# The last token's table rows gathered as two halves, each with its own signal, on eight cores

## The diff under test

For the last token of layer 1 alone, the table is seen as one of 32768 rows of 4 KB, and two indirect DMAs are issued in place of one, each of 128 rows of 4 KB: the first with indices 2i, into the first half of the slot, the second with indices 2i+1, into the second half. The first signals the slot's usual semaphore, on which `dot` waits; the second signals `last_v`, on which `combine` now waits as well. The doubled indices are made by two small VectorE operations after the twelfth token of layer 1.

```diff
+        halves = sb("halves", [P, 2], U32)
...
                     e.wait_ge(S[before[0]], before[1])
+                    if n == NT + TOK - 1:
+
+                        e.wait_ge(S["halved"], 1)
+                        by_half = uv[layer].rearrange("n (h d) -> (n h) d", h=2)
+                        for h in range(2):
+                            g.indirect_dma_start(ring[slot][:, h * D:(h + 1) * D], None, by_half,
+                                                 bass.IndirectOffsetOnAxis(ap=halves[:, h:h + 1], axis=0))\
+                                .then_inc(S["last_v" if h else f"gathered{slot}"], 16)
+                        continue
...
                 e.wait_ge(S["coef"], n + 1)
+                if n == NT + TOK - 1:
+
+                    e.wait_ge(S["last_v"], 16)
...
+                elif t == TOPK_PARTS + 1:
+                    group, col = group_of(1, TOK - 1)
+                    for h in range(2):
+                        ch.inc(ts(halves[:, h:h + 1], index[:, group, col:col + 1], 2.0, float(h), ALU.mult, ALU.add))
+                    ch.wait()
+                    e.nop().then_inc(S["halved"], 1)
```

## The program it belongs to

```python
eid = jnp.take_along_axis(cid, pos, axis=-1).reshape(PEER_CHUNK, PEER_HEADS * PEER_TOPK)
g = jax.nn.softmax(top, axis=-1).reshape(PEER_CHUNK, PEER_HEADS * PEER_TOPK)
u = jnp.take(u_tab, eid, axis=0)
a = jax.nn.gelu(jnp.einsum('cd,ced->ce', xc, u), approximate=False)
coef = (g * a.astype(jnp.float32)).astype(xc.dtype)
return jnp.einsum('ce,ced->cd', coef, jnp.take(v_tab, eid, axis=0))
```

## The kernel as it stood

| what | us |
|---|---|
| time, median of 3 runs | 514.72 (513.51 to 516.91) |
| the profiled execution: its own time | 504.16 |
| the profiled execution: span of its slowest core, core 5 | 502.4 |
| spans of the eight cores | 495.5 to 502.4 |
| busy over the span: TensorE matmuls | 368.3 |
| busy over the span: VectorE | 189.2 |
| busy over the span: ScalarE | 92.5 |
| busy over the span: GpSimd | 66.9 |

### Its profile

How to read it: one execution, slowest core, us unless ns; L and a number is a source line. 1 busy time by engine, 2 the same in 40 slices (tenths; PEclk the granted TensorE clock), 3 DMA queues, 4 the chain that set the end, 5 groups by cost and what they waited for, 6 DMA issues and landing times.

```text
span 502.4 us, 5202 instructions; the slowest of 8 cores (495.5 to 502.4 us)
## 1 busy us (share of the span) xinstructions
PE 368.3 (73%) x1972; PEld 136.4 (27%) x1972; DVE 189.2 (38%) x486; ACT 92.5 (18%) x238; POOL 66.9 (13%) x86
## 2 busy tenths in 40 slices
PE   2857999997978688168758577699575367777775
PEld 1303474632443223012112121222332122222221
DVE  0254113332010327266538643302126475533333
ACT  3200111223221121013111411200013013111111
POOL 3000000000000002122332321000000322233220
PEclk9956989999787798557795967589959655555555
DMA  8999999999999989999999999899997599999994
GB/s 220 343 334 338 334 342 337 329 335 338 323 339 344 338 253 335 341 341 344 334 339 339 339 343 315 258 331 346 329 339 292 175 307 338 342 339 344 336 343 164
DMA packets 23101, 160.72 MB, mean 320 GB/s; under 512 B 2564, under 2 KB 3076, under 8 KB 4132
## 3 DMA queue, kind: packets, MB, share of 16 engines
q1 hardware_dynamic: 13572, 91.18, 54.3%
q0 software_dynamic: 9504, 69.21, 40.5%
HBM read 160.25 MB, written 0.13 MB: 319 GB/s over the span
## 4 chain that ended last, share of the span: by engine, by line
DMA 39%; PE 38%; issue 13%; DVE 6%; ACT 2%; SPq 1%; POOL 0%; POOLq 0%; ACTq 0%; DVEq 0%
DMA ring<-uv,index 30%; PE PS L493 9%; DMA ring<-mod_t 8%; PE PS L746 5%; PE PS L472 5%; PE PS L539 3%; DVE ring L1221 3%; PE PS L629 1%; PE PS L599 1%; PE PS L735 1%; SPq L361 1%; PE PS L655 1%; ACT coef L952 1%; PE PS L654 1%; PE PS L556 1%
## 5 line engine op out<-in xcount | busy, mean ns | idle before, releaser
L746 PE MATMUL PS<-ring,coef 128*32 128x256 f32 (+1 forms) x392 | 84.9, 702 | 77.2 <-ACT coef L952 76.9
L1221 DVE CUSTOM_DVE_ANT_0 ring<-ring,PS 128x1024 f32<-128x1024 f32 x66 | 80.6, 1222 | 109.4 <-DMA ring<-uv,index 98.5
L445 POOL DMA_INDIRECT ring<-uv,index x66 | 62.0, 939 | 418.6 <-DVE index L1171 278.3
L472 PE MATMUL PS<-ring,scol 128*32 128x512 f32 (+1 forms) x448 | 57.4, 637 | 18.5 <-DMA ring<-mod_t 18.5
L735 PE MATMUL PS<-x_rows,pick_row 98*128 98x512 f32 x132 | 69.6, 624 | 0.0
L948 ACT ACTIVATE gelus<-dots 128x1 f32<-128x1 f32 x66 | 13.4, 203 | 180.4 <-DVE dots L1221 180.4
L735 PEld LDWEIGHTS PS<-x_rows,pick_row 98*128 98x128 f32 x132 | 29.0, 273 | 63.8 <-issue 60.4
L746 PEld LDWEIGHTS PS<-ring,coef 128*32 128x32 f32 (+1 forms) x392 | 12.4, 136 | 119.7 <-ACT coef L952 119.0
L472 PEld LDWEIGHTS PS<-ring,scol 128*32 128x32 f32 x448 | 13.1, 120 | 52.0 <-DMA ring<-mod_t 31.5
L493 PE MATMUL PS<-big,xf 128*34 128x512 f32 x96 | 23.4, 652 | 1.5 <-DVE xf L1143 1.5
L952 ACT ACTIVATE coef<-gelus,gateT 128x1 f32<-128x1 f32 x66 | 19.5, 295 | 2.3 <-ACT gelus L948 0.2
(11 more groups left out here) (228 smaller groups left out, 345.2 us busy)
## 6 DMA issues: line engine op xcount, KB each, us to landing
ring<-mod_t SPq DMA_DIRECT2D x48, 1024.0 KB, 15.9
big<-cin_t SPq DMA_DIRECT2D x12, 1024.0 KB, 16.3
ring<-wq_t SPq DMA_DIRECT2D x8, 1024.0 KB, 16.3
ring<-win_t SPq DMA_DIRECT2D x4, 1024.0 KB, 32.8
ring<-wout_t SPq DMA_DIRECT2D x4, 1024.0 KB, 19.5
ring<-cout_t SPq DMA_DIRECT2D x4, 1024.0 KB, 25.7
big<-xa_in SPq DMA_DIRECT2D x4, 576.0 KB, 8.8
big<-qb_w SPq DMA_DIRECT2D x1, 1152.0 KB, 31.2
```

The lines of the kernel that those rows point to most:

```text
L445: g.indirect_dma_start(ring[slot][:], None, uv[layer], bass.IndirectOffsetOnAxis(ap=index[:, group, col:col + 1], axis=0))\
L472: ins = mm(PS[g * MODW:(g + 1) * MODW, 3, 0:n], s, w[:, i, g, :], start=c == 0, stop=c == NC - 1)
L746: ins = mm(PS[rows_ * h:rows_ * h + count, 2, 0:cols], band[:, NT - 1 - t:NT - 1 - t + count], ring[TOKEN_AT[n][0]][:, D + h * cols:D + (h ...
L1221: v_.tensor_tensor_reduce(out=first, in0=first, in1=PS[:, b:b + 2, :].rearrange("p b t -> p (b t)"), scale=1.0, scalar=0.0, op0=ALU.mult, ...
```

## On the chip

The kernel now needs 0.64% less time.

| | kernel before | changed kernel |
|---|---|---|
| time, median of 6 runs, us | 514.12 (505.69 to 516.91) | 507.64 (502.03 to 517.25) |
| the profiled execution: its own time, us | 504.16 | 502.58 |
| the profiled execution: slowest core's span, us | 502.4 | 500.8 |
| mean of its eight cores' spans, us | 499.2 | 497.4 |
| ratio of the times | 1 | 0.9936, 95% interval 0.9907 to 0.9964 |

In part of the executions some cores are granted a lower TensorE clock (about 0.69 to 0.72 in the mean, in place of 0.725 and above), most of them take 10 us or more longer, and the ratio is made without the executions that could be told by that. It is the mean of three times of the changed kernel (502.58, 502.03 and 503.14 us) over that of two of the kernel before (505.98 and 505.69 us). It says 3.3 us less, within 1%, and its interval excludes the 0.9 us forecast.

The account below looks back on a forecast made before the run. It took the gathers to bound the kernel, with only the way after the last landing open to shortening. Removing 1.2 us and adding 0.3 us for smaller packets gave -0.9 us, hence 513.8 us, range 511.8 to 516.0.

Parts of the forecast that it names:

- What bounds the end: Last token's tail: gathers bound it; only the 1.90 us from last landing to last combine can be shortened.
- Removed, 1.2 us: Last dot: starts when the first half lands, 1.23 us early at about 494.95, with VectorE just free.
- The price of two gathers: Last token's gather: 256 packets of half the size in place of 128 land 0.3 us later, an estimate without a row.
- The second issue hidden: GpSimd, near 486.3: the added second issue of 0.94 us is hidden, as the queue is full.
- The total: Whole kernel: 513.8 us, range 511.8 to 516.0, with chance 0.96 of staying within 1%.
- The size of the change: Whole kernel: 0.9 us less, 0.2%, below the 3.4 us by which the runs of before differ.

Follow-up runs that it names:

- the first timing: The changed kernel (last token's gather split in two) against the kernel before: medians 507.64 us against 514.12 us, ratio 0.9936.
- the eight profiles: Kernel before twice, changed kernel three times, and one each of side parts only, dot waiting for both halves, earlier spread: 206.9 to 219.0 us to first dot.

## Review

### Why the prediction was right about the tail and wrong about the time

**Main cause.** The last dot (VectorE's sum over the `u` half) no longer waits for the whole megabyte of the last token: it starts once the first half has landed, and the second half lands while it runs or just behind it, 0.7 to 1.2 us before the last combine needs it. The way from the dot of the last token but one to the last combine fell from 4.52 us to 3.53 us, mean of eight cores: 0.99 us. With the dot made to wait for both halves, and all else of the change kept, it was 4.81 us. Of the measured ratio of 0.9936, which is 3.3 us, the 0.99 us are the only part that an experiment shows to belong to the change.

**What bounds the end: right.** The forecast said that the gathers bound the end and that only the 1.90 us between the last landing and the last combine can be shortened. That way stayed 1.90 to 1.91 us in every kernel; it now begins earlier.

**Removed, 1.2 us, less 0.3 us for smaller packets, 0.9 us in sum: right in size, in part by luck.** Measured were 0.99 us. The forecast let the first half land half a landing's distance (1.23 us) early, with VectorE just free. The halving itself held: where the landings are recorded, the first half came 1.26 to 1.28 us after the landing before it (three cores; 1.54 us on a fourth), and the second 1.24 to 1.26 us after the first. But in four of eight cores something else was last: TensorE spreads the last token (copies it to all partitions, an input of the dot) only after the combine of the last token but two, and the dot stood 0.55 to 0.60 us for it. With that spread moved one place forward no core waited for it, and where the landings were close the two dots stood 1.25 to 1.27 us apart instead of 1.78 to 1.82 us; the mean of the eight cores did not fall with it (3.48 us), as the first half came later on other cores, on one 2.39 us between the dots. In two cores the dot followed the one before it at once. So the step that was missed, the wait for the spread, is 0.3 us in the mean of the eight cores (four waits of 0.55 to 0.60 us), which is about what the forecast had put at smaller packets without a row for it; the two misses cancel, and that the sum came within 0.1 us of the measured 0.99 us is luck as far as these two terms go.

The forecast had checked VectorE and the combine, and not the spread, which was hidden before because the landing came later still. The core that it read would not have shown it. There the last spread ended at 494.77 us, ahead of the 494.95 us at which the first half was expected:

```profile
493.55 1.22 PE L735 MATMUL PS<-x_rows,pick_row 98*128 98x512 f32 x2
```

On core 6 of the same execution of the kernel before the last two dots start at 493.59 and 496.04 us, half of that way is over at 494.82 us, and the spread ends only at 495.24 us:

```profile
493.59 1.22 DVE L1221 CUSTOM_DVE_ANT_0 ring<-ring,PS 128x1024 f32<-128x1024 f32 x1 [1.25 <-DMA ring<-uv,index]
...
494.02 1.22 PE L735 MATMUL PS<-x_rows,pick_row 98*128 98x512 f32 x2
...
496.04 1.22 DVE L1221 CUSTOM_DVE_ANT_0 ring<-ring,PS 128x1024 f32<-128x1024 f32 x1 [1.22 <-DMA ring<-uv,index]
```

Read from all cores, the rows of before had the wait in them.

**The price of two gathers, 0.3 us of later landing by guess: not shown.** With the dot waiting for both halves the last two dots were 2.91 us apart in the mean of eight cores, against 2.61 us with one gather. Of these 0.3 us, 0.1 us lie behind the landing: VectorE, which has one more wait there, started 0.11 to 0.12 us after the second half had landed, in place of 0.02 us (that the added wait is the reason was not tested; in the changed kernel, where the dot waits for the first half alone, it is 0.02 to 0.03 us). The landings themselves were 2.81 us apart in the mean, against 2.61 us, and the 0.2 us that are left are not clear of the scatter, as single cores differ by 0.4 us and the mean of eight by 0.15 us. The closest landings of any core were 2.46 us apart, against 2.45 us in the kernel before. The Trainium skill, "DMA: Bandwidth & Descriptors", section "Why small descriptors are slow (HBM only)", puts a fixed few cycles and 32 bytes of metadata on each packet, which for packets of 4 KB in place of 8 KB would be, as an estimate from that page, one to two per cent of the transfer, under 0.05 us of 2.5 us. The closest landings agree with that.

**The second issue hidden: right.** It came 1.20 us after the first on the slowest core, 0.94 us long, with older gathers in the queue, and in all eight cores the last combine waited for its coefficients and not for the second half. The two added VectorE operations took 0.15 us each, near 434 us, some 50 us ahead of the two gathers.

**The total, 513.8 us with a range from 511.8 to 516.0: wrong.** The step that failed is the last one, which subtracted 0.9 us from the median of three runs, 514.72 us, and took their 3.4 us as the scatter. The profiled execution of the same kernel, at 504.16 us, stood in the table 10 us lower and was not used. Three more runs of the kernel before gave 505.98 and 505.69 us beside 514.81 us: there are two groups, and a median falls in one or the other or between. The changed kernel's runs do the same, 502.03 to 503.14 us and 512.14 to 517.25 us, and its median of 507.64 us is the middle between the groups. So the mechanism was sized rightly, but the level from which it was subtracted was that of one group, and 507.64 us lies below the range because three of the changed kernel's six runs fell into the other. A range for the time had to hold both.

**The size of the change: 0.9 us forecast, 3.3 us by the ratio.** The interval excludes the forecast. The ratio rests on three times of the changed kernel, 502.58 us in the mean, and two of the kernel before, 505.84 us; with that kernel's profiled execution (504.16 us) as a third it would be 2.7 us. The interval also is too narrow for this kernel: on another chip the kernel before, against itself, gave 1.0094 with an interval from 1.0039 to 1.0149. The changed kernel, timed twice more, gave 1.008 and 1.001. The mean span of the dies whose four cores all had a mean clock of 0.725 or more, a measure chosen after the runs, was 0.7 us less than before in the last of these, with a standard error of 0.5 us for the difference, and 1.55 us less in the one ahead of it, with 0.7 us; both fit 1.0 us, and 3.3 us is more than two standard errors off. With the side parts of the change alone (the doubled indices and the wait for them, one gather) the same measure differs by less than 0.1 us from the kernel before, with a standard error of 0.5 us, so they hold no gain of 2 us. That the surplus of 2.3 us in the first timing is scatter is argued from these and not shown: the spans by core of those runs of before are not on record.

**What scatters.** The time up to the first dot of layer 0 was 206.9 to 219.0 us in the eight profiles, ahead of anything that the change touches. It follows the granted clock. In those eight executions 24 of the 64 cores had a clock of 0.81 from 85 to 110 us, and they reached the first dot at 219.5 to 225.6 us; the other 40 had 1.00 there and reached it at 203.8 to 212.3 us. No core had 0.81 in the profiled executions of the first timing, 504.16 and 502.58 us.

### What to carry to other kernels

A gather whose two halves have different readers can be split for its last use alone: the gain is the dot's share of the tail, here 1.0 us, once, and it is only as large as the next releaser allows, so list every input of the instruction that is to start early, and look at it in all cores and not in the slowest alone. When a gain of 0.2% is forecast, read it from the stage in all cores and not from the total; time the unchanged kernel against itself first, as its own ratio here strayed by 0.9%. When the profiled execution lies 10 us from the median, the range has to hold both groups of runs. And a term put in without a row, here 0.3 us, can be made up for by one that was forgotten.

### What the runs showed of the hardware

The lower clock came by pairs of neighbouring cores (0 and 1, 2 and 3, 4 and 5, 6 and 7), not by whole dies. Here is the stretch from 85 to 110 us of cores 0, 1, 2 and 3, which are one die, in the profiled execution of the kernel before against itself (columns: stretch, its length, busy us of PE, PEld, DVE, ACT, POOL, PE clock, DMA share, GB/s):

```profile
85.00:110.00 25.00, 25.00 (x136) 13.43 (x135) 5.34 (x10) 5.68 (x11) 0.00 (x0) 0.81 1.00 335
...
85.00:110.00 25.00, 25.00 (x136) 13.44 (x135) 5.80 (x11) 5.68 (x11) 0.00 (x0) 0.81 1.00 336
...
85.00:110.00 25.00, 25.00 (x165) 12.48 (x167) 6.97 (x14) 6.37 (x12) 0.00 (x0) 1.00 1.00 340
...
85.00:110.00 25.00, 25.00 (x153) 12.89 (x152) 6.26 (x12) 7.00 (x14) 0.00 (x0) 1.00 1.01 339
```

TensorE is busy throughout on all four, and two of them are at 0.81 and two at full clock. In the eight profiled executions each pair was either wholly at 0.81 in this stretch (12 pairs) or wholly at 1.00 (20 pairs). The Trainium skill, "TensorE: Matmul & The Clock Gate", section "Seeing it yourself", describes a peak-current limit that takes a whole die to 13/16 of full speed, 0.81, when three of its cores run dense matmuls. The level is the one seen here; the extent is not, as it struck two cores of a die with four busy ones, and none in the two profiled executions of the first timing, where TensorE was busy for the whole stretch on all eight cores. There the measurement decides. What makes the clock fall on some pairs, and on none in other executions, was not tested.
